# Stick-breaking attention: the running sum of later keys carried as one row with the head bias

**Profiler page.** How to read it: one execution, slowest core, us unless ns; L and a number is a source line. 1 busy time by engine, 2 the same in 40 slices (tenths; PEclk the granted TensorE clock), 3 DMA queues, 4 the chain that set the end, 5 groups by cost and what they waited for, 6 DMA issues and landing times.

```text
span 400.3 us, 6932 instructions; the slowest of 8 cores (397.0 to 400.3 us)
## 1 busy us (share of the span) xinstructions
PE 382.2 (95%) x2918; PEld 351.6 (88%) x2918; DVE 191.9 (48%) x420; ACT 114.4 (29%) x212; POOL 73.1 (18%) x115
## 2 busy tenths in 40 slices
PE   4899999999999999999999999999999999999980
PEld 4788878888699999899999999989999999999980
DVE  1696169920117557856676424240755565520002
ACT  3662120110214224344352440035432333230010
POOL 3321043000053213228723000013000000010001
PEclk9999999999999999999999999999999999999996
DMA  5999510290191409998895299995888886479505
GB/s 116 287 273 327 170 55 26 72 314 34 28 318 47 166 2 291 318 90 175 295 313 210 87 173 246 327 336 194 285 304 286 304 268 259 158 271 286 178 2 53
DMA packets 12414, 79.50 MB, mean 199 GB/s; under 512 B 2608, under 2 KB 4784, under 8 KB 7904
## 3 DMA queue, kind: packets, MB, share of 16 engines
q1 hardware_dynamic: 8432, 74.99, 61.2%
q10 hardware_dynamic: 3296, 2.31, 3.8%
q0 software_dynamic: 656, 1.76, 1.2%
HBM read 77.82 MB, written 1.24 MB: 197 GB/s over the span
## 4 chain that ended last, share of the span: by engine, by line
PE 94%; DMA 2%; DVE 1%; ACT 1%; issue 0%; POOL 0%; SPq 0%; DVEq 0%
PE ps L939 25%; PE ps L1144 20%; PE ps L879 12%; PE ps L923 11%; PE ps L1160 10%; PE ps L1126 4%; PE ps L1010 3%; PE ps L1035 2%; DMA ring<-w_in 2%; PE ps L1020 2%; PE ps L1025 2%; DVE sub L798 1%; PE ps L936 0%; PE ps L910 0%; PE ps L930 0%; PE ps L1075 0%
## 5 line engine op out<-in xcount | busy, mean ns | idle before, releaser
L1144 PE MATMUL ps<-h,ring 128*128 128x131 f32 x704 | 80.2, 275 | 0.3 <-ACT h L568 0.3
L1144 PEld LDWEIGHTS ps<-h,ring 128*128 128x128 f32 x704 | 79.8, 190 | 0.7 <-issue 0.5
L939 PE MATMUL ps<-h,ring 128*128 128x131 f32 (+2 forms) x640 | 79.8, 280 | 0.0
L939 PEld LDWEIGHTS ps<-h,ring 128*128 128x128 f32 x640 | 74.7, 189 | 4.7 <-issue 3.3
L1160 PE MATMUL ps<-g_t,ring 128*128 128x129 f32 x352 | 39.5, 274 | 0.0
L1160 PEld LDWEIGHTS ps<-g_t,ring 128*128 128x128 f32 x352 | 39.4, 191 | 0.0
L839 DVE SCALAR_TENSOR_TENSOR conv<-up_x,conv_p,conv 128x131 f32<-128x131 f32 x88 | 27.3, 352 | 13.9 <-ACT conv L580 13.2
L580 ACT ACTIVATE conv<-up_x,conv_p 128x131 f32<-128x131 f32 x44 | 19.5, 490 | 47.9 <-DVE up_x L829 47.9
L419 POOL TENSOR_SCALAR soft_hi<-soft 128x520 fp32r<-128x520 f32 x16 | 17.1, 1069 | 68.6 <-DVE soft L746 68.6
L523 ACT ACTIVATE soft<-zb 128x520 f32<-128x520 f32 x16 | 10.2, 639 | 61.7 <-DVE zb L709 61.7
L923 PE MATMUL ps<-w_lo,x_hi 128*128 128x512 f32 x64 | 25.3, 396 | 0.0
(11 more groups left out here) (177 smaller groups left out, 547.6 us busy)
## 6 DMA issues: line engine op xcount, KB each, us to landing
ring<-w_in SPq DMA_DIRECT2D x11, 2048.0 KB, 17.3
ring<-w_up SPq DMA_DIRECT2D x11, 2048.0 KB, 10.4
ring<-w_dn SPq DMA_DIRECT2D x8, 1408.0 KB, 7.6
ring<-w_br SPq DMA_DIRECT2D x3, 2048.0 KB, 11.9
x_raw<-x_keys SPq DMA_DIRECT2D x8, 513.0 KB, 9.9
ring<-w_out SPq DMA_DIRECT2D x2, 2048.0 KB, 12.4
ring<-w_in SPq DMA_DIRECT2D x8, 256.0 KB, 10.8
x_str<-x_keys ACTq DMA_DIRECT2D x1, 524.0 KB, 14.4
```

The costliest lines, as they stand in the source:

```text
L939: t = M(out, w[:, k, ct * P:(ct + 1) * P], x[:, k, cols], start=(k == 0), stop=(k == count - 1))
L1144: t = M(tiles(UP_BANKS[n % 4], 2, NQ)[:, i, :], panel(p, KT)[:, k, (2 * (n % 2) + i) * P:(2 * (n % 2) + i + 1) * P], h2[:, k, :], start=(k ...
```

**Starting point.**

| what | before |
|---|---|
| median of three runs | 400.42 us |
| the profiled execution, its time | 402.09 us |
| its span on the slowest core | 400.3 us (cores: 397.0 to 400.3) |
| TensorE matmuls, busy share | 95% |
| VectorE, ScalarE, GpSimd, busy share | 48%, 29%, 18% |
| TensorE's share of the chain that ended last | 94% |
| of it the sums against neg_ones (L1020), against neg_tri (L1025) | 2%, 2% |

**Computes.**

```python
def stick_breaking(q, k, v, bias, qpos):
    z = (einsum('bqhd,bkhd->bhqk', q, k) * SB_SCALE + bias[None, :, None, None])
    mask = kpos[None, :] < qpos[:, None]
    log_rest = where(mask, log_sigmoid(-z), 0.0)
    after = cumsum(log_rest, axis=3, reverse=True) - log_rest
    a = where(mask, exp(log_sigmoid(z) + after), 0.0)
    return einsum('bhqk,bkhd->bqhd', a, v)
```

**Modification.**

`later` and its parts are gone. A tile `carry` (float32r) has four used blocks of rows: row 0 holds the high part of one row, row 32 its low part, row 64 (and 65 to 95) the bias, row 96 (and those after it) the bias's low part. `pick` is a matrix of zeros with ones in rows 0, 32, 64 and 96, so that one matmul a half adds all four rows to every key. The row itself is read from partition 0 of the scores of the step before, after that step's sums: scores less zb there is minus the sum of softplus over that whole block and all later ones. Rows that stay (zeros, bias, its low part) are written in the first two steps of each head group.

```diff
@@ pool
+            G.memset(pick[:, :].bitcast(F32), 0.0).then_inc(pick_zero, 1)
+            pool.wait_ge(pick_zero, 1)
+            for row in CARRY_ROWS:
+                G.memset(pick[row:row + 1, :].bitcast(F32), 1.0).then_inc(pick_made, 1)
+                pool.wait_ge(pick_made, CARRY_ROWS.index(row) + 1)
...
-                if j == 0:
-                    pool.wait_ge(bias_made, HEADS)
-                    if i:
-                        pool.wait_ge(cum_ps, i - 1)
-                    G.tensor_scalar(later_hi[i % 2][:, :, :, :], later0[:, g, :, :, :], 1.0, 0.0, ALU.mult, ALU.add).then_inc(lhi_made, 1)
                 pool.wait_ge(sp_made, i + 1)
                 if i >= 2:
                     pool.wait_ge(cum_ps, i - 1)
                 G.tensor_scalar(soft_hi[i % 2][:, :, :, :], soft[i % 2][:, :, :, :], 1.0, 0.0, ALU.mult, ALU.add).then_inc(sphi_made, 1)
-                if j < NT - 1:
-                    pool.wait_ge(later_made, later_upto(i))
-                    if i:
-                        pool.wait_ge(cum_ps, i)
-                    G.tensor_scalar(later_hi[(i + 1) % 2][:, :, :, :], later[(i + 1) % 2][:, :, :, :], 1.0, 0.0, ALU.mult, ALU.add
-                                    ).then_inc(lhi_made, 1)
@@ head_probs (ScalarE)
                 act.wait_ge(cum_ps, i + 1)
+                if (i + 1) % NT:
+                    act.wait_ge(carry_raw, carried(i + 1))
+                    act.wait_ge(rows_zero, 2 * ((i + 1) // NT) + 2)
+                    A(carry[(i + 1) % 2][0:1, :, :, :], carry_row[:, :, :, :], ACT.Copy).then_inc(carry_hi, 1)
                 A(flat(probs[i % 3][:, :, :, :]), scores(i), ACT.Exp).then_inc(a_made, 1)
@@ VectorE
-                V.scalar_tensor_tensor(flat(zb[i % 3][:, :, :, :]), flat(later0[:, g, :, :, :]), -float(P), scores(i), ALU.mult, ALU.add
-                                       ).then_inc(zb_made, 1)
+                V.tensor_tensor(flat(zb[i % 3][:, :, :, :]), scores(i), flat(bias_t[:, g, :, :, :]), ALU.add).then_inc(zb_made, 1)
...
-                V.tensor_tensor(later_lo[i % 2][:, :, :, :], later0[:, g, :, :, :] if j == 0 else later[i % 2][:, :, :, :],
-                                later_hi[i % 2][:, :, :, :].bitcast(F32), ALU.subtract).then_inc(llo_made, 1)
+                if j:
+                    dve.wait_ge(cum_ps, i)
+                    V.tensor_tensor(flat(carry_row[:, :, :, :]), scores(i - 1)[0:1], flat(zb[(i - 1) % 3][0:1, :, :, :]), ALU.subtract
+                                    ).then_inc(carry_raw, 1)
+                if j < 2:
+                    if g:
+                        dve.wait_ge(cum_ps, i - 1)
+                    dve.wait_ge(bias_made, HEADS)
+                    V.memset(carry[i % 2][0:DH, :, :, :].bitcast(F32), 0.0).then_inc(rows_zero, 1)
+                    V.tensor_copy(carry[i % 2][DH:P, :, :, :], bias_t[DH:P, g, :, :, :]).then_inc(bias_hi, 1)
+                    dve.wait_ge(bias_hi, 2 * g + j + 1)
+                    V.tensor_tensor(carry[i % 2][96:P, :, :, :], bias_t[96:P, g, :, :, :], carry[i % 2][96:P, :, :, :].bitcast(F32),
+                                    ALU.subtract).then_inc(bias_lo, 1)
                 s = soft[i % 2][:, :, :, :]
                 dve.wait_ge(ln1_made, i + 1)
                 V.scalar_tensor_tensor(s, zb[i % 3][:, :, :, :], 0.0, s, ALU.max, ALU.add).then_inc(sp_made, 1)
-                if j < NT - 1:
...
-                    V.tensor_tensor(later[(i + 1) % 2][:, :, :, :], before, s, ALU.add).then_inc(later_made, 1)
+                if j:
+                    dve.wait_ge(carry_hi, carried(i))
+                    V.tensor_tensor(carry[i % 2][32:33, :, :, :], carry_row[:, :, :, :], carry[i % 2][0:1, :, :, :].bitcast(F32),
+                                    ALU.subtract).then_inc(carry_lo, 1)
@@ head_sums (TensorE)
                 pe.wait_ge(zb_made, i + 1)
-                pe.wait_ge(llo_made, i + 1)
-                for part in (later_hi, later_lo):
-                    for hh in range(2):
-                        M(scores(i)[:, hh, :], neg_ones[:, :], flat(part[i % 2][:, :, :, :])[:, hh, :], start=False, stop=False,
-                          skip_group_check=True)
+                pe.wait_ge(bias_lo, 2 * g + min(j, 1) + 1)
+                pe.wait_ge(rows_zero, 2 * g + min(j, 1) + 1)
+                if j:
+                    pe.wait_ge(carry_lo, carried(i))
+                for hh in range(2):
+                    M(scores(i)[:, hh, :], pick[:, :], flat(carry[i % 2][:, :, :, :])[:, hh, :], start=False, stop=False,
+                      skip_group_check=True)
                 pe.wait_ge(splo_made, i + 1)
```

More of the change, by code:

```diff
@@ L147, in build @@
         neg_tri = sb("neg_tri", [P, P], F32R)
+        pick = sb("pick", [P, P], F32R)
         mask_b = sb("mask_b", [P, 2, 2, NA], BF16)
@@ L205, in build @@
         soft_lo = [sb(f"soft_lo{i}", [P, 2, 2, NA], F32R, s_mix) for i in range(2)]
[L206 to L209, removed]
+        carry = [sb(f"carry{i}", [P, 2, 2, NA], F32R, s_mix) for i in range(2)]
+        carry_row = sb("carry_row", [1, 2, 2, NA], F32, s_mix)
+        bias_t = sb("bias_t", [P, 2, 2, 2, NA], F32, s_mix)
         q_t = sb("q_t", [P, PAIRS, NQ], F32, s_mix)
@@ L254, in build @@
         page_in = [sem(f"page_in{i}") for i in range(2 * NPG)]
-        (params_in, k_first, k_sum_made, sel_made, before_in, before_ps, before_made, vsg_made, pages_in, v_sum_made, k_raw, sq_added, stream_in, id_in, consts, masks, sq_made,
+        (params_in, pick_zero, pick_made, rows_zero, bias_hi, bias_lo, carry_raw, carry_hi, carry_lo, k_first, k_sum_made, sel_made, before_in, before_ps, before_made, vsg_made, pages_in, v_sum_made, k_raw, sq_added, stream_in, id_in, consts, masks, sq_made,
          ln_made, rs_made, k_left, v_ps, v_left, q_ps, q_made, qcol_made, bias_made, rows_made, z_ps, zb_made, abs_made,
-         exp_made, ln1_made, sp_made, later_made, cum_ps, a_made, av_ps, yc_made, side_ps, side_left, dec_qk, dec_z, dec_abs,
+         exp_made, ln1_made, sp_made, cum_ps, a_made, av_ps, yc_made, side_ps, side_left, dec_qk, dec_z, dec_abs,
          dec_e, dec_l, dec_sp, dec_cum, dec_arg, dec_exp, dec_av, dec_out, sgw_made, pool_step, pool_made, pool_part, gate_dve,
@@ L261, in build @@
          xlo_made, whi_made, wlo_made, sum_made, ss_key, k1_ps, kw_used, rt_part, rt_made, hsum_made, h_ready, state_in,
-         sphi_made, splo_made, lhi_made, llo_made, kv_stored, conv_stored, y_made, y_first) = (sem(n) for n in (
-            "params_in", "k_first", "k_sum_made", "sel_made", "before_in", "before_ps", "before_made", "vsg_made", "pages_in", "v_sum_made", "k_raw", "sq_added", "stream_in", "id_in",
+         sphi_made, splo_made, kv_stored, conv_stored, y_made, y_first) = (sem(n) for n in (
+            "params_in", "pick_zero", "pick_made", "rows_zero", "bias_hi", "bias_lo", "carry_raw", "carry_hi", "carry_lo", "k_first", "k_sum_made", "sel_made", "before_in", "before_ps", "before_made", "vsg_made", "pages_in", "v_sum_made", "k_raw", "sq_added", "stream_in", "id_in",
             "consts", "masks", "sq_made", "ln_made", "rs_made", "k_left", "v_ps", "v_left", "q_ps", "q_made", "qcol_made",
-            "bias_made", "rows_made", "z_ps", "zb_made", "abs_made", "exp_made", "ln1_made", "sp_made", "later_made", "cum_ps",
+            "bias_made", "rows_made", "z_ps", "zb_made", "abs_made", "exp_made", "ln1_made", "sp_made", "cum_ps",
             "a_made", "av_ps", "yc_made", "side_ps", "side_left", "dec_qk", "dec_z", "dec_abs", "dec_e", "dec_l", "dec_sp",
@@ L271, in build @@
             "sum_made", "ss_key", "k1_ps", "kw_used", "rt_part", "rt_made", "hsum_made", "h_ready", "state_in", "sphi_made",
-            "splo_made", "lhi_made", "llo_made", "kv_stored", "conv_stored", "y_made", "y_first"))
+            "splo_made", "kv_stored", "conv_stored", "y_made", "y_first"))
         NPARAM = 9
@@ L521, in _ @@
                     act.wait_ge(splo_made, i - 1)
-                    act.wait_ge(later_made, later_upto(i - 2))
                 A(t, zb[i % 3][:, :, :, :], ACT.Abs).then_inc(abs_made, 1)
@@ L670, in _ @@
                 g, pi, hh = hd // 4, hd // 2 % 2, hd % 2
-                V.tensor_scalar(later0[:, g, hh, pi, :], bias_h[:, hd:hd + 1].to_broadcast([P, NA]), -1.0 / P, None, ALU.mult
+                V.tensor_scalar(bias_t[:, g, hh, pi, :], bias_h[:, hd:hd + 1].to_broadcast([P, NA]), 1.0, None, ALU.mult
                                 ).then_inc(bias_made, 1)
@@ L733, in _ @@
                                     z_dec[:, :, :].rearrange("p g h -> p (g h)"), ALU.add).then_inc(dec_arg, 1)
[L735 to L738, removed]
-                    dve.wait_ge(bias_made, HEADS)
-                else:
-                    dve.wait_ge(later_made, later_upto(i - 1))
-                V.tensor_tensor(later_lo[i % 2][:, :, :, :], later0[:, g, :, :, :] if j == 0 else later[i % 2][:, :, :, :],
-                                later_hi[i % 2][:, :, :, :].bitcast(F32), ALU.subtract).then_inc(llo_made, 1)
```

(19 more changed lines are left out.)

**Effect.** The edit saved 0.51% of the run time.

| what | before | after |
|---|---|---|
| median of the runs beside one another | 401.04 us | 398.71 us |
| ratio, 95% interval | | 0.9949 (0.9929 to 0.9969) |
| the profiled execution, its time | 402.09 us | 399.45 us |
| its span on the slowest core (all cores) | 400.3 us (397.0 to 400.3) | 397.7 us (391.7 to 397.7) |
| head loop, first scores to first branch matmul | 109.98 us on each of the 8 cores | 107.41 to 107.43 us |

The kernel became faster by 0.5%: 0.0051 x 401.04 = 2.0 us, between 1.2 and 2.8 us by the interval. (The medians are 2.3 us apart; the ratio leaves out one slow execution of each kernel, 420.73 and 418.26 us.) The head loop shows the gain without noise, 109.98 - 107.43 = 2.55 us, the same on every core to 0.02 us; TensorE's work behind it did not change.

What follows compares the result with a forecast made beforehand. TensorE's own work, without idle time in the head loop, was taken to set the end there: 400.4 us less 3.8 for sixteen matmul pairs, plus 0.5 for stalls and waits, gave 397.1 us, range 395.6 to 399.4.

Steps and rivals of the forecast that it cites:

- The 0.24 us a pair, 3.8 us in all: Head loop, TensorE: four matmuls a step become two; a pair takes 0.24 us, 3.8 us over sixteen steps.
- work taken off VectorE and GpSimd: Head loop: the running sum, its cast and its low part go, which costs nothing today, so no gain was counted.
- the tightest steps: Head loop: the tightest step leaves 4.0 us for the loop between engines; steps with gate halves on both sides over 5.
- the new chain: Each head-loop step: PSUM read 0.70, softplus 0.70, high part 1.07, low part 1.02; with handoffs about 3.8 us.
- later stages would shift whole: After the head loop: stages move as a whole, as weight panels are asked for when TensorE frees the ring.
- the 0.5 us taken off for stalls and waits: Head loop: allowance of 0.5 us for stalls and waits, set against the 3.8 us gain.
- the step after the change of head group: Head loop: the only step expected to stall, by some tenths of a us, with three more VectorE operations behind the carry.
- the carry's high part on ScalarE: Head loop: stands ahead of the exponential and was taken to run beside the chain.
- The strongest way to the other side: Head loop: chain exceeds its slack in each step, TensorE waits sixteen times, 403 us; chance of slower 0.07.

**Why the prediction was right in its direction and too high in the gain.**

The main cause of the measured gain is TensorE's own time. The head loop has no idle time on TensorE in the kernel before, and one pair of matmuls fewer in each of sixteen steps takes 3.8 us out of it. Taking only that pair out of the kernel before, with all other work left in place, brought the loop from 109.98 to 106.17 us; putting a pair on zeros into the changed kernel brought it from 107.43 to 111.07 us. The 0.24 us a pair, 3.8 us in all, was predicted and held.

That work taken off VectorE and GpSimd would count for nothing also held: with the second pair put back, the kernel was 0.25% slower than before although the running sum, its cast and its low part were gone.

That the tightest steps would leave the new chain enough time held: in the step with a short pooling side between the sums, 4.03 us passed between the values and the triangular sums, and TensorE did not wait. The margin of 0.41 us there is partly luck: the low part of the softplus took 0.70 us, where the sum had 1.02, as the cast of the running sum no longer ran beside it.

That later stages would shift whole held: 160.66 us before and 160.67 us after, from the first branch matmul to the start of TensorE's last two.

What failed is the size of one term, the 0.5 us taken off for stalls and waits. The prediction said that only the step after the change of head group would stall, by some tenths, for its three more VectorE operations behind the carry. It is that step which stalls, but for 1.22 us, in two waits. Three things were not in the sum. First, in that step the low part of the softplus took 1.40 us and not 1.02, because GpSimd starts its pooling right behind the high part and the two collide; before, a short cast of the running sum stood there and the low part took 1.04. Holding the pooling back in that one step gave 0.70 us back (a loop of 106.72 us). Second, the chain does not end with the sums: VectorE works in order, so the next step's scores with bias (zb) came late too, ScalarE after it, and the scores two steps on waited for its exponential, a second wait, which cost 0.46 us on top of the first 0.76. Third, the carry's high part on ScalarE was taken to run beside the chain at no cost; it took 0.62 us right ahead of that exponential. The exponential began 0.43 us after ScalarE had done the next step's softplus, and the scores' idle mark is 0.40 us, so that without this copy they would hardly have waited; that is an estimate, as no run moved the copy. With the three VectorE operations moved to earlier steps the loop fell to 106.22 us, which gave back 1.21 us, so they are enough to explain the loss.

In sum: 3.77 - 1.22 = 2.55 us in the loop, where 3.8 - 0.5 = 3.3 us was forecast. The whole kernel's time moved by 2.0 us (1.2 to 2.8), which agrees with the loop and not with the forecast; the time of 398.7 us itself lies within the range given, though 0.6 of the 1.6 us by which it exceeds the forecast comes from the kernel before, which took 401.0 us beside it and not the 400.4 that the sum began with.

The strongest way to the other side, a chain too long in each step, did not happen: outside the two waits each step gained its 0.24 us in full.

Whether either repair makes the whole kernel faster than the change as it stands is not shown by the times: the ratio to the kernel before was 0.9926 with the fixed rows moved and 0.9923 with the pooling held back, against 0.9949 for the change, with intervals that overlap. It is shown in the loop alone.

**What to carry to other kernels.**

Where one engine is busy without a gap, count its instructions: removing a pair of matmuls paid the 0.24 us from its start to the next one's, and relieving the neighbours paid nothing. If the removal makes that engine's input depend on its own last output, add up the chain for every step that differs, not the typical one: set-up work placed behind the read that starts the chain lengthens it (1.6 us of such work cost 1.2 us here), and can be done steps earlier in tiles of its own. And follow a late operation past the first wait it causes: an engine that works in order hands the delay on to its next step.

**What the runs showed of the hardware.**

An operation with two inputs in SBUF on VectorE and one on GpSimd did not run at full speed side by side. VectorE's low part took 0.70 us with GpSimd quiet, and 1.40 us beside a pooling operation that had begun 0.13 us earlier; it ended 0.56 us after that operation did. GpSimd's high part took 1.12 us beside a VectorE operation on a single partition (the low part of the carry, 0.69 us), which had begun 0.06 us earlier, and 0.63 us when none was running. The Trainium skill, page "SBUF — State Buffer", section "Who interferes with whom", has the second input of such a VectorE instruction come through a read interface shared with GpSimd, calls the shared ports an exclusive lock, and lets the order of issue decide which of the two is blocked. Both cases agree with that: the one that began later ended about as late as if it had waited. Step 8 of the changed kernel fits less well:

```profile
177.60 0.77 POOL L426 DMA_DIRECT2D pool_out<-a_ext  x1
177.76 2.47 DVE L753 TENSOR_TENSOR soft_lo<-soft,soft_hi 128x520 fp32r<-128x520 f32 x1 [0.81 <-POOL soft_hi L418]
178.36 1.30 POOL L402 TENSOR_TENSOR win<-a_ext 128x640 f32<-128x640 f32 x1
```

There the low part began 0.60 us before the pooling operation, while GpSimd issued a DMA, and still ended 0.57 us after it. What held it from the start is not shown.

In the four test kernels TensorE paused on some cores for 0.24 to 2.02 us, marked "issue", in 10 of 32 records of cores; in the traces of before and after none of the 16 records has one. The pause stands at one place of each kernel's program: behind 582 recorded matmuls of the loop in the three tests on the changed kernel and behind 586 in the one on the kernel before, 65.3 to 65.7 us into the loop. The DMA records point to the loading of the program: a 16 KiB packet of the queue that the profile's page calls "instruction" lands ahead of that place, in most records several us ahead. In the ten with a pause it landed less than 1.2 us ahead of the place or behind it, and TensorE went on 0.8 to 1.5 us after it; in the other 22 and in the eight of the changed kernel it landed at least 1.7 us ahead. The longest pause began at 183.26 us of the span; the packet landed at 184.06, and TensorE went on at 185.29. Why the packet was late there is not shown. The loops above are read from cores where such a pause did not lengthen them.
